# Expert passes of 96 places instead of 128 in a two-layer hybrid trunk

**Trace summary.** How to read it: one execution, slowest core, us unless ns; L and a number is a source line. 1 busy time by engine, 2 the same in 40 slices (tenths; PEclk the granted TensorE clock), 3 DMA queues, 4 the chain that set the end, 5 groups by cost and what they waited for, 6 DMA issues and landing times.

```text
span 1383.5 us, 18740 instructions
## 1 busy us (share of the span) xinstructions
PE 1356.1 (98%) x6306; PEld 1119.5 (81%) x6306; DVE 1122.4 (81%) x1076; ACT 909.9 (66%) x867; POOL 188.2 (14%) x310
## 2 busy tenths in 40 slices
PE   8999999999999999999999999999999999999996
PEld 6888888877878888888888888888888888888884
DVE  6676454567779889888988988898898889889886
ACT  6745444446476777677777767767776776777772
POOL 1311000003301111111111111111111111111110
PEclk9999999999999999999999999999999999999998
DMA  9348556542459999999999999999999999999992
GB/s 314 104 147 287 193 183 193 189 152 92 166 188 349 380 378 368 355 391 358 358 367 380 364 361 386 352 361 373 379 363 363 382 355 356 379 379 361 362 365 81
DMA packets 200878, 422.55 MB, mean 305 GB/s; under 512 B 13276, under 2 KB 40004, under 8 KB 200836
## 3 DMA queue, kind: packets, MB, share of 16 engines
q1 hardware_dynamic: 163844, 287.99, 58.4%
q0 software_dynamic: 36512, 132.92, 25.1%
q10 hardware_dynamic: 480, 1.10, 0.3%
HBM read 419.88 MB, written 2.10 MB: 305 GB/s over the span
## 4 chain that ended last, share of the span: by engine, by line
PE 93%; issue 2%; DVE 2%; POOL 1%; ACT 1%; POOLq 0%; DVEq 0%; ACTq 0%
PE pb L1796 44%; PE pb L1817 21%; PE pb L1423 21%; PE pb L1804 2%; PE pb L1771 1%; PE pb L1515 1%; DVE s13l L962 1%; POOL arena L542 1%; PE pb L1439 0%; PE pb L1758 0%; PE pb L1649 0%; DVE s2l L968 0%; PE pb L1559 0%; PE pb L1429 0%; DVE arena L1145 0%
## 5 line engine op out<-in xcount | busy, mean ns | idle before, releaser
L962 DVE TENSOR_TENSOR s13l<-w,s13h 128x2048 fp32r<-128x2048 f32 x269 | 614.8, 2286 | 22.8 <-ACT s13h L630 15.6
L630 ACT ACTIVATE s13h<-w 128x2048 fp32r<-128x2048 f32 x269 | 513.5, 1915 | 53.1 <-DMA w<-in_moe_w 52.3
L1796 PE MATMUL pb<-s13h,hT_h 128*128 128x512 f32 x896 | 355.2, 396 | 1.1 <-DVE hT_l L1310 1.1
L1796 PE MATMUL pb<-s13h,hT_l 128*128 128x512 f32 x896 | 349.8, 390 | 0.0
L1796 PE MATMUL pb<-s13l,hT_h 128*128 128x512 f32 x896 | 349.2, 390 | 0.0
L968 DVE TENSOR_TENSOR s2l<-w,s2h 128x1024 fp32r<-128x1024 f32 x246 | 300.2, 1221 | 13.6 <-PE pb L1423 12.1
L637 ACT ACTIVATE s2h<-w 128x1024 fp32r<-128x1024 f32 x246 | 257.2, 1051 | 5.5 <-DMA w<-in_moe_w 5.5
L562 POOL DMA_DIRECT2D w<-in_moe_w x224 | 118.6, 529 | 868.0 <-DVE s2l L968 851.6
L1796 PEld LDWEIGHTS pb<-s13h,hT_l 128*128 128x128 f32 x896 | 168.2, 188 | 36.0
L1796 PEld LDWEIGHTS pb<-s13h,hT_h 128*128 128x128 f32 x896 | 168.4, 188 | 35.1 <-DVE s13l L962 1.6
L1796 PEld LDWEIGHTS pb<-s13l,hT_h 128*128 128x128 f32 x896 | 168.5, 188 | 33.1
(11 more groups left out here) (253 smaller groups left out, 1096.6 us busy)
## 6 DMA issues: line engine op xcount, KB each, us to landing
w<-in_moe_w SPq DMA_DIRECT2D x224, 1024.0 KB
w<-in_moe_w POOLq DMA_DIRECT2D x224, 512.0 KB, 6.5
w<-in_dense_w SPq DMA_DIRECT2D x40, 512.0 KB
w<-in_w_in SPq DMA_DIRECT2D x15, 1024.0 KB
w<-in_dense_w POOLq DMA_DIRECT2D x21, 512.0 KB, 5.7
w<-in_w_out SPq DMA_DIRECT2D x8, 1024.0 KB
w<-in_dense_w SPq DMA_DIRECT2D x4, 384.0 KB
x_sb<-in_x SPq DMA_DIRECT2D x2, 512.0 KB, 4.7
```

The source lines that it names most:

```text
L630: nc.scalar.activation(s13h[:, n % HI], w13_wide[n % R13], ACT.Copy).then_inc(w13_hi, 1)
L962: V.tensor_tensor(s13l[:, n % LO], w13_wide[n % R13], s13h[:, n % HI].bitcast(fp32), ALU.subtract).then_inc(w13_lo, 1)
L1796: ins = mm(pb[:, q // 2, :], y[:, x, :], v[:, k, :], start=x == 0 and i == 0, stop=x == KD - 1 and i == 2)
```

**Starting point.**

| what | value |
|---|---|
| time, median of 3 runs | 1386.21 us (1384.85 to 1388.79) |
| the profiled execution's own time | 1385.34 us |
| its span | 1383.5 us |
| PE busy | 1356.1 us (98%) |
| PE weight loads busy | 1119.5 us (81%) |
| DVE busy | 1122.4 us (81%) |
| ACT busy | 909.9 us (66%) |
| HBM read | 419.88 MB |
| matmuls of `up`, L1796 | 3 groups of 896 |
| matmuls of `down`, L1817 | 3 groups of 448 |
| chain that ended last | PE 93%: L1796 44%, L1817 21%, L1423 (dense part and mixers) 21% |

**Computes.**

```python
def moe_ffn(h, w_router, w1, w3, w2):          # layer 1
    t = h.reshape(-1, D)                       # 256 tokens, D = 1024
    logits = (t @ w_router).astype(jnp.float32)
    top_v, top_i = lax.top_k(logits, TOP_K)    # TOP_K = 2 of N_EXPERTS = 8
    gate = jax.nn.softmax(top_v, axis=-1)
    combine = jnp.sum(jax.nn.one_hot(top_i, N_EXPERTS) * gate[..., None], axis=1)
    for e in range(N_EXPERTS):                 # D_FF_EXPERT = 3584
        out = out + combine[:, e:e + 1] * swiglu(t, w1[e], w3[e], w2[e])
    return out
```

**Modification.**

`PASS` becomes 96. The stationary operands of `up` and `down` have 96 columns, the transposes' moving operand and the places of the one-hot matrix have 96, and the scatter contracts over 96 partitions. The bound `last_step` becomes 7, 15 or 23: a second round over all experts when any has more than 96 tokens, and a third when any has more than 192. The buffers keep their layout in steps of 128. The copies and products of ScalarE and VectorE on the token side shrink in the same way, and are left out below.

```diff
@@ -40,8 +40,8 @@
 NE = DFE // UF
-PASS = 128
-NJ = E * (SEQ // PASS)
+PASS = 96
+NJ = E * -(-SEQ // PASS)
 KH = KD // 2
...
@@ -183,8 +183,8 @@
 
-        y_h, y_l = hT_h[:, :, PASS:SEQ], hT_l[:, :, PASS:SEQ]
-        eT_h, eT_l = (g[:].rearrange("p b s -> p (b s)").rearrange("p (b s) -> p b s", s=PASS) for g in (gT_h, gT_l))
+        y_h, y_l = hT_h[0:PASS, :, P:SEQ], hT_l[0:PASS, :, P:SEQ]
+        eT_h, eT_l = (g[:].rearrange("p b s -> p (b s)").rearrange("p (b s) -> p b s", s=P)[:, :, 0:PASS] for g in (gT_h, gT_l))
         xT = arena[:, XT_AT:XT_AT + KD * SEQ].rearrange("p (k s) -> p k s", k=KD)
...
@@ -467,6 +467,11 @@
                     load_expert(e + E, e)
+                with sp.If(last_step >= 2 * E):
+                    with sp.Fori(0, E) as e:
+                        load_expert(e + 2 * E, e)
+                with sp.Else():
+                    sp.nop()
             with sp.Else():
...
@@ -580,8 +585,8 @@
 
-                pool.indirect_dma_start(out=xg, out_offset=None, in_=x_rows,
-                                        in_offset=bass.IndirectOffsetOnAxis(ap=token_at[:, 0:1], axis=0)
+                pool.indirect_dma_start(out=xg[0:PASS], out_offset=None, in_=x_rows,
+                                        in_offset=bass.IndirectOffsetOnAxis(ap=token_at[0:PASS, 0:1], axis=0)
                                         ).then_inc(s_xg, 16)
...
@@ -606,6 +611,14 @@
                 load_down(2 * E - 1, E - 1, gather=False)
+                with pool.If(last_step >= 2 * E):
+                    pool.wait_ge(ix_r, 2 * E)
+                    gather_rows()
+                    with pool.Fori(0, E - 1) as e:
+                        load_down(e + 2 * E, e)
+                    load_down(3 * E - 1, E - 1, gather=False)
+                with pool.Else():
+                    pool.nop()
             with pool.Else():
...
@@ -877,12 +890,12 @@
                     act.wait_ge(eg_r, j * NB + b)
-                nc.scalar.activation(m_sil, pb[:, 0, :], ACT.Silu).then_inc(esil_r, 1)
+                nc.scalar.activation(m_sil[0:PASS], pb[0:PASS, 0, :], ACT.Silu).then_inc(esil_r, 1)
 
             def turned_high(j, b):
 
                 act.wait_ge(egT_ps, j * NB + (b + 1))
-                nc.scalar.activation(eT_h, pb[:, 6, :].rearrange("p (b s) -> p b s", b=4), ACT.Copy).then_inc(gTh_r, 1)
+                nc.scalar.activation(eT_h, pb[:, 6, :].rearrange("p (b s) -> p b s", b=4)[:, :, 0:PASS], ACT.Copy).then_inc(gTh_r, 1)
 
...
@@ -1279,8 +1292,10 @@
             link(V.reduce_max(last_f[0:1, 0:1], pb[0:1, 4, 0:E], AX.X))
-            link(V.tensor_scalar(last_f[0:1, 1:2], last_f[0:1, 0:1], float(PASS), float(E), ALU.is_gt, ALU.mult))
-            link(V.tensor_scalar(last_f[0:1, 1:2], last_f[0:1, 1:2], float(E - 1), None, ALU.add))
+            link(V.tensor_scalar(last_f[0:1, 1:2], last_f[0:1, 0:1], float(PASS), None, ALU.is_gt))
+            link(V.tensor_scalar(last_f[0:1, 0:1], last_f[0:1, 0:1], float(2 * PASS), None, ALU.is_gt))
+            link(V.tensor_tensor(last_f[0:1, 1:2], last_f[0:1, 1:2], last_f[0:1, 0:1], ALU.add))
+            link(V.tensor_scalar(last_f[0:1, 1:2], last_f[0:1, 1:2], float(E), float(E - 1), ALU.mult, ALU.add))
             V.tensor_copy(last_ij[:], last_f[0:1, 1:2]).then_inc(route_r, 1)
...
@@ -1745,7 +1760,7 @@
                         for t in range(NT):
-                            ins = mm(pb[:, 2 + i, (k % 4) * PASS:(k % 4 + 1) * PASS],
+                            ins = mm(pb[:, 2 + i, (k % 4) * P:(k % 4) * P + PASS],
                                      xs[:, t, k * P:(k + 1) * P], onehot[:, t, :],
...
@@ -1755,8 +1770,8 @@
                     for k in range(4 * i, 4 * i + 4):
-                        ins = nc.tensor.transpose(pb[:, 2 + i, (k % 4) * PASS:(k % 4 + 1) * PASS],
-                                                  xg[:, k * P:(k + 1) * P], ident[:])
+                        ins = nc.tensor.transpose(pb[:, 2 + i, (k % 4) * P:(k % 4) * P + PASS],
+                                                  xg[0:PASS, k * P:(k + 1) * P], ident[0:PASS, 0:PASS])
                     ins.then_inc(gx_ps, 1)
...
@@ -1768,7 +1783,7 @@
                     for i, y in enumerate((y_h, y_l)):
-                        ins = mm(pb[:, bank + half, :], onehotT[:, t, :], y[:, 4 * half:4 * half + 4],
+                        ins = mm(pb[:, bank + half, :], onehotT[0:PASS, t, :], y[:, 4 * half:4 * half + 4],
                                  start=i == 0, stop=i == 1)
...
@@ -1793,7 +1808,7 @@
                     for i, (y, v) in enumerate(((xsel_h, h), (xsel_h, l), (xsel_l, h))):
-                        ins = mm(pb[:, q // 2, :], y[:, x, :], v[:, k, :],
+                        ins = mm(pb[0:PASS, q // 2, :], y[:, x, :], v[:, k, :],
                                  start=x == 0 and i == 0, stop=x == KD - 1 and i == 2)
...
@@ -1801,7 +1816,7 @@
                 for i in range(4):
-                    ins = nc.tensor.transpose(pb[:, 6, i * P:(i + 1) * P], m_g[:, i * P:(i + 1) * P], ident[:])
+                    ins = nc.tensor.transpose(pb[:, 6, i * P:i * P + PASS], m_g[0:PASS, i * P:(i + 1) * P], ident[0:PASS, 0:PASS])
                 ins.then_inc(egT_ps, 1)
...
@@ -1814,7 +1829,7 @@
                     for half in range(2):
-                        ins = mm(pb[:, 4 + half, :], g[:, m % 4, :], w[:, half * 512:(half + 1) * 512],
+                        ins = mm(pb[0:PASS, 4 + half, :], g[:, m % 4, :], w[:, half * 512:(half + 1) * 512],
                                  start=m == 0 and i == 0, stop=m == N2 - 1 and i == 2)
...
```

More of the change, by code:

```diff
@@ L854, in gathered_high @@
                 nc.scalar.activation(xsel_h[:, 4 * i:4 * i + 4, :], pb[:, 2 + i, :]
-                                     .rearrange("p (k s) -> p k s", k=4), ACT.Copy).then_inc(xh_r, 1)
+                                     .rearrange("p (k s) -> p k s", k=4)[:, :, 0:PASS], ACT.Copy).then_inc(xh_r, 1)
             gathered_high(0, 0)
@@ L860, in _ @@
             for t in range(NT):
-                ins = nc.scalar.activation(onehotT[:, t], ones_pp[:], ACT.Copy, scale=0.0)
+                ins = nc.scalar.activation(onehotT[0:PASS, t], ones_pp[0:PASS], ACT.Copy, scale=0.0)
             ins.then_inc(ohT_r, 1)
             for half in range(2):
-                nc.scalar.activation(y_h[:, 4 * half:4 * half + 4], ones_pp[:].unsqueeze(1).to_broadcast((P, 4, P)),
+                nc.scalar.activation(y_h[:, 4 * half:4 * half + 4], ones_pp[0:PASS].unsqueeze(1).to_broadcast((PASS, 4, P)),
                                      ACT.Copy, scale=0.0).then_inc(yh_r, 1)
@@ L906, in step @@
                         act.wait_ge(ohT_ps, j + 1)
-                        nc.scalar.activation(onehotT[:], pb[:, 7, 0:NT * P].rearrange("p (t c) -> p t c", t=NT),
+                        nc.scalar.activation(onehotT[0:PASS], pb[0:PASS, 7, 0:NT * P].rearrange("p (t c) -> p t c", t=NT),
                                              ACT.Copy).then_inc(ohT_r, 1)
@@ L922, in step @@
                 for half in range(2):
-                    nc.scalar.activation(y_h[:, 4 * half:4 * half + 4], pb[:, 4 + half, :]
+                    nc.scalar.activation(y_h[:, 4 * half:4 * half + 4], pb[0:PASS, 4 + half, :]
                                          .rearrange("p (k c) -> p k c", k=4), ACT.Copy).then_inc(yh_r, 1)
@@ L1309, in gathered @@
                     ks = slice(4 * i, 4 * i + 4)
-                    V.tensor_tensor(xsel_l[:, ks, :], pb[:, 2 + i, :].rearrange("p (k s) -> p k s", k=4),
+                    V.tensor_tensor(xsel_l[:, ks, :], pb[:, 2 + i, :].rearrange("p (k s) -> p k s", k=4)[:, :, 0:PASS],
                                     xsel_h[:, ks, :].bitcast(fp32), ALU.subtract).then_inc(xsel_r, 1)
@@ L1336, in product @@
                     dve.wait_ge(egT_ps, j * NB + b)
-                V.tensor_tensor(m_g, m_sil, pb[:, 1, :], ALU.mult).then_inc(eg_r, 1)
+                V.tensor_tensor(m_g[0:PASS], m_sil[0:PASS], pb[0:PASS, 1, :], ALU.mult).then_inc(eg_r, 1)
             def turned_low(j, b):
                 dve.wait_ge(gTh_r, j * NB + (b + 1))
-                V.tensor_tensor(eT_l, pb[:, 6, :].rearrange("p (b s) -> p b s", b=4), eT_h.bitcast(fp32),
+                V.tensor_tensor(eT_l, pb[:, 6, :].rearrange("p (b s) -> p b s", b=4)[:, :, 0:PASS], eT_h.bitcast(fp32),
                                 ALU.subtract).then_inc(egT_r, 1)
@@ L1369, in step @@
                         dve.wait_ge(ix_ps, j + 1)
-                        V.tensor_copy(token_at[:], pb[:, 7, 2 * P:2 * P + 1]).then_inc(ix_r, 1)
+                        V.tensor_copy(token_at[0:PASS], pb[0:PASS, 7, 2 * P:2 * P + 1]).then_inc(ix_r, 1)
                 product(j, NB - 1)
@@ L1385, in step @@
                     ks = slice(4 * half, 4 * half + 4)
-                    ins = V.tensor_tensor(y_l[:, ks], pb[:, 4 + half, :].rearrange("p (k c) -> p k c", k=4),
+                    ins = V.tensor_tensor(y_l[:, ks], pb[0:PASS, 4 + half, :].rearrange("p (k c) -> p k c", k=4),
```

(4 more changed lines are left out.)

**Forecast.** TensorE, busy without a gap, was taken to bound the experts, with the DMA engines close behind. Only the transposes were to shrink: 1386.2 - 2 = 1384 us, range 1377 to 1389, if no expert has more than 96 tokens.

**Outcome.** New time over old: 1.0023, so close to no change.

The change takes 1389.90 us (median of 16 runs, 1387.16 to 1394.95) against 1386.88 us before (16 runs, 1383.98 to 1388.97). The ratio is 1.0023 with a 95% interval of 1.0015 to 1.0031: a quarter of a per cent slower, within the 0.3% that the prediction called no change, and 0.9 us above its range. The profiled execution took 1387.16 us, the fastest of the 16, so its trace shows a little less of the loss than the median does.

A forecast was written before the change was run, and what follows sets the result against it.

The forecast's parts named there:

- TensorE bounds the experts and nothing waits: In the expert part TensorE was read as busy 110.00 of 110 us at the full granted clock, waiting for nothing.
- The other limit that was named: In the expert part, the DMA engines at a share of 0.99 and 369 GB/s, close beside TensorE's limit.
- A matmul costs its moving columns: In `up` and `down`, 512 moving columns at 0.23 us, 504 times a pass: 116 us stay with 96 stationary columns.
- The weight load lies under the matmul before it and does not show: On TensorE, loading the stationary operand was claimed hidden under the preceding matmul, so a narrower one changes nothing.
- The transposes give 2 us: In `turn` and `turn_rows`, smaller transposes were to save 2 us of 26.6 us.
- the quarter that was named: Saving on the transposes if they went by moving columns: 6.7 us of 26.6 us, of which a third was counted on.
- The 288 transposes of the sum: Count of transposes in eight passes, 28 in `turn` and 8 in `turn_rows` each, at 0.09 us: 26.6 us.
- ScalarE, VectorE and the router's extra operations lie off the path: Smaller copies were to bring nothing, as TensorE waits for nothing; two more router vector operations well under 1 us.
- One expert above 96 tokens: Expert loop runs again if one expert has 97 to 128 tokens: eight passes of 123 us, about 2345 us; one in four.

**Why the prediction was wrong.**

The main cause: with 96 instead of 128 stationary columns a matmul of 512 moving columns starts 230.1 ns after the one before it and no longer 227.4 ns, and there are 4032 of them on a TensorE that hardly ever waits. That is 4032 x 2.7 = 10.9 us, an estimate from the traces. With the narrow stationary operand alone in the kernel before, it took 1395.8 us against 1386.2, 9.7 us more; with the full 128 columns put back into the changed kernel, it took 1379.1 us against the 1389.9 of the change, 10.8 us less. The rest of the change, above all the smaller transposes, gives 7.1 us back, and 3.0 us of loss were measured.

The forecast was 2 us faster, with no change beyond 0.3% as the likeliest outcome. That the time moved by only 0.2% is luck: two effects of 7 and 10 us nearly cancelled, where the forecast had 2 and 0.

- **TensorE bounds the experts and nothing waits.** Right. It is busy for 960.00 of 960 us before and after, at a granted clock of 1.00, the higher of the two levels (2.4 GHz). Its one wait, for the product of the last transposes, is 1.49 us before and 1.25 us after. So what a matmul's distance gained or lost reached the end: 3870 distances longer by 2.7 ns are 10.3 us, and the kernel with nothing else changed lost 9.7 us. The other limit that was named, the DMA engines at a share of 0.99, did not bind, as the kernel with full width and small transposes streamed the same weights in 7.1 us less.
- **A matmul costs its moving columns, so the 504 large matmuls of a pass stay at 504 x 0.23 us with 96 stationary columns.** This step failed: the loss from the stationary width was put at nothing and measured 9.7 us alone, 10.8 us within the change. The rows behind it compared 384 with 512 moving columns, both with 128 stationary ones, and said nothing of another stationary width. They were also read at 0.01 us, where 0.23 us stands for 226.7 as well as for 233 ns; with 4032 matmuls, 3 ns are 12 us. A difference that small is seen only over many starts.
- **The weight load lies under the matmul before it and does not show.** Right for its duration: the load's record fell from 188 to 162 ns with 96 columns and to 134 ns with 64, and neither brought time. The Trainium skill ("TensorE: Matmul & The Clock Gate", section "LDWEIGHTS") has the load go by the columns at 1.2 per ns; by it 32 fewer are 27 ns, an estimate, and the trace agrees with 26 ns. What this step hid is that the stationary width still goes into the distance. Whether by the load or by the partitions that are written, no run shows.
- **The transposes give 2 us.** Right in sign and too small. The distance between two of them fell from 108.4 to 82.9 ns, by 24%, the quarter that was named and then cut to a third of itself. The argument for cutting took the rate of the large matmuls, 0.45 ns per column, while transposes run at 108.4 / 128 = 0.85 ns per column before and 82.9 / 96 = 0.86 after. They gave 5.8 us. All that is not the stationary width of the large matmuls (`up` and `down`) gave 7.1 us (1379.1 against 1386.2 us), known to about 2.5 us. The 288 transposes of the sum are 280 in the trace, since the first expert's rows are gathered by matmuls. Whether the 96 moving columns or the 96 partitions do it was not tried.
- **ScalarE, VectorE and the router's extra operations lie off the path.** Right for the copies: that of the transposed product fell from 599 to 491 ns, and TensorE stayed at 960.00 of 960 us in the stretch of the experts. The one exception is that wait at the end, where the copies shortened it, so that 0.24 us of the 5.8 us come from the smaller copies. The router's operations were not measured alone; the first matmul of the experts starts at 398.94 us before and at 398.56 us in the change.
- **One expert above 96 tokens would mean eight more passes, one chance in four.** It did not happen: `up` has three groups of 896 matmuls, which is 8 x 28 x 4. A profile of the kernel before could not tell this; the counts are in the data. The 2345 us that were given for that case are a little low: the eight passes take 969.5 us in the trace, so eight more would end near 2356 us, an estimate.

Of the sum, 1386.2 - 2 = 1384 us was forecast; -7.1 and +9.7 in place of -2 and 0 give 1386.9 + 2.6 = 1389.5 us, and 1389.9 us was measured, closer than the 2.5 us to which each term is known.

What stays open is why the stationary width goes into the distance. It is neither a step below 128 nor a slope: the means are 227.5 ns at 128, 232.6 at 127, 230.1 at 96 and 230.0 at 64, and the times of otherwise equal kernels 1379.1, 1401.2, 1389.9 and 1388.8 us (with 64, the products of places 64 to 95 are missing from the output). At 128 and 127 columns the stream stands at one of a few distances for whole chunks of 12 matmuls, nearly the same in each pass. The start of the next load does not tell them apart: at 127 columns it comes 3.3 ns after the matmul's start where the distance is 227 ns, and 2.6 ns after it where the distance is 233 ns. The Trainium skill ties a faster way of loading to exactly 128 weights of a type other than FP32 ("TensorE: Matmul & The Clock Gate", section "Weight-path perf modes — Fast Weight Load (FWL) and DoubleRow"). The operands here are fp32r, rounded float32; the load's record shows no jump between 128 and 127 columns (188 ns both) while the distance does, and no run here shows whether that way of loading is behind it.

**What to carry to other kernels.**

Where matmuls of full moving width run back to back on a TensorE that never waits, try the stationary operand at its full 128 columns first, even when the last ones are empty: in this kernel no narrower width throughout (127, 96 or 64) was as fast, and 127 was the worst. Narrow instead the small matmuls around them: here the transposes, at 96 moving columns and 96 partitions, which with full-width matmuls gave 0.5%. And when thousands of equal instructions lie on the path, read their distance over a hundred starts, not over two.

**What the runs showed of the hardware that was not expected.**

- 127 stationary columns cost 5.1 ns more per matmul than 128 (232.6 against 227.5 ns), 22 us over the kernel, more than 96 or 64 do.
- The distance between equal matmuls takes a few fixed values: 226.7 and about 233 ns at 127 columns, 226.7 with some chunks at 229 to 231 at 128, 228 to 232 ns for nearly all at 96, and a spread from 224 to 236 ns at 64. At 127 and 128 columns it repeats chunk by chunk in nearly every pass.
- A change of the granted clock at the start of the experts costs little but shows: eight matmuls up to 427 ns apart at 0.51, next to the lower level of 1.2 GHz, instead of 230 ns at 1.00. That is 1.6 us in the trace of the kernel with only the stationary operand narrowed.
- Transposes of float32 data cost 0.85 ns per moving column and the products of rounded float32 0.44 (226.7 / 512), about half.
- The Trainium skill ("TensorE: Matmul & The Clock Gate", section "Back-to-back issue gap") gives about 131 ns for a sustained matmul of 512 columns with its load; here, with fp32r operands at the full granted clock and without a wait, it is 226.7 ns at best, nearer to its isolated gap of 216 ns. The measurement decides.
